# Packing four 32-row experts into one step of a mixture of experts, with modulation after the transposes and part of the last sums on TensorE

**Profile.** One profiled execution on the slowest core, in us unless ns is written; L12 is line 12 of the kernel. 1 busy time (PEld: TensorE's weight loads), 2 busy tenths in 40 slices (PEclk: granted clock), 3 DMA queues, 4 the chain that ended last, 5 costly groups with the idle time before them and its releaser, 6 DMA issues. The chain is left out here.

```text
span 1666.4 us, 23171 instructions
## 1 busy us (share of the span) xinstructions
PE 1436.1 (86%) x9368; PEld 742.4 (45%) x9368; DVE 726.3 (44%) x1087; ACT 372.7 (22%) x737; POOL 396.1 (24%) x429
## 2 busy tenths in 40 slices
PE   3999999998999897669979996288899999999970
PEld 0635457456454453335879543233343343231330
DVE  2258556854555754872847645511111111010117
ACT  3200211222344444612432122010111111010103
POOL 0000000351765765742547100000000000000005
PEclk9899999998999998889988998599999999999995
DMA  9633300004960000137020403799999999999537
GB/s 365 239 135 127 114 0 0 1 0 139 349 225 1 0 1 10 39 91 91 13 76 34 165 0 110 322 428 427 427 426 409 424 427 428 429 427 427 231 151 302
DMA packets 110131, 333.75 MB, mean 200 GB/s; under 512 B 41759, under 2 KB 74814, under 8 KB 94661
## 3 DMA queue, kind: packets, MB, share of 16 engines
q1 hardware_dynamic: 91130, 297.16, 45.7%
q0 software_dynamic: 5968, 21.50, 3.4%
q10 hardware_dynamic: 12928, 13.63, 2.7%
HBM read 278.00 MB, written 54.27 MB: 199 GB/s over the span
## 5 line engine op out<-in xcount | busy, mean ns | idle before, releaser
L2726 PE MATMUL psum<-arena 128*32 128x512 f32 (+2 forms) x2352 | 482.6, 606 | 22.5 <-DMA arena<-in_expert_w_gate 7.0
L2726 PEld LDWEIGHTS psum<-arena 128*32 128x32 f32 (+2 forms) x2352 | 151.7, 128 | 323.8 <-issue 320.0
L828 PE MATMUL psum<-arena 128*128 128x512 f32 (+1 forms) x416 | 167.1, 558 | 1.0 <-DVE arena L280 1.0
L923 POOL TENSOR_TENSOR arena<-arena 128x512 f32<-128x512 f32 x112 | 145.4, 1321 | 90.7 <-DVE arena L941 67.4
L2658 DVE TENSOR_TENSOR arena<-arena,psum 128x512 f32<-128x512 f32 x20 | 13.8, 688 | 319.6 <-PE psum L2726 319.6
L2566 POOL DMA_INDIRECT arena<-normed_rows,arena x21 | 19.9, 945 | 514.0 <-PE psum L2717 458.8
L405 DVE TENSOR_REDUCE q_hl<-psum 128x1 fp32r<-128x1280 f32 x64 | 94.6, 1479 | 73.1 <-PE psum L397 73.1
L828 PEld LDWEIGHTS psum<-arena 128*128 128x128 f32 x416 | 79.0, 193 | 88.6 <-issue 80.7
L990 ACT ACTIVATE arena<-psum 128x512 f32<-128x512 f32 x160 | 86.7, 598 | 79.3 <-PE psum L1037 79.3
L2669 DVE SCALAR_TENSOR_TENSOR small<-psum,small,arena 128x512 f32<-128x512 f32 x40 | 28.2, 746 | 137.3 <-PE psum L2726 137.3
L835 PE MATMUL psum<-arena 128*128 128x512 f32 (+1 forms) x256 | 84.8, 487 | 0.0
(11 more groups left out here) (391 smaller groups left out, 1864.4 us busy)
## 6 DMA issues: line engine op xcount, KB each, us to landing
arena<-in_expert_w_gate SPq DMA_DIRECT2D x32, 2048.0 KB, 27.0
arena<-in_expert_w_up SPq DMA_DIRECT2D x32, 2048.0 KB, 26.6
arena<-in_expert_w_down SPq DMA_DIRECT2D x32, 2048.0 KB, 23.0
expert_out<-small SPq DMA_DIRECT2D x1, 28672.0 KB, 87.1
arena<-in_mod_w SPq DMA_DIRECT2D x24, 1024.0 KB, 5.9
expert_out<-small ACTq DMA_DIRECT2D x20, 512.0 KB, 10.3
arena<-in_w_in SPq DMA_DIRECT2D x2, 3072.0 KB, 11.0
arena<-in_x SPq DMA_DIRECT2D x8, 512.0 KB, 13.8
```

Source lines behind the costliest of these rows:

```text
L828: last = nc.tensor.matmul(b[:, 0:nt], w[:, k, i * P:(i + 1) * P], hT[:, k, t0:t0 + nt], **flags)
L923: nc.gpsimd.tensor_tensor(acc[:, p % 2, b], acc[:, p % 2, b], pT[:, order2(p, j, b) % 8], ALU.add).then_inc(s2_add, 1)
L2726: last = nc.tensor.matmul(psum[c:c + m, bank, :], lhs[:, k, c:c + m], w.rearrange("p (k f) -> p k f", k=n)[:, k, cols], start=k == 0, stop ...
```

**Timings so far.**

| what | value |
|---|---|
| median of 3 runs | 1667.18 us (1666.46 to 1671.0) |
| the profiled execution's own time | 1668.96 us |
| its span in the trace | 1666.4 us |
| mean granted TensorE clock | 0.935 of full speed |
| PE busy | 1436.1 us (86%) |
| DVE busy | 726.3 us (44%) |
| POOL busy | 396.1 us (24%) |
| first product of `w_in` starts (L828) | 63.99 us |
| 32 small matmuls that turn the modulation rows (L783) | 6.98 us, from 43.16 |
| first expert product (L2726) starts | 1086.87 us |
| the last load of an expert's weights is issued | 1584.71 us |
| last expert product ends | 1617.81 us |

**Reference program.**

```python
h_l = rms_norm(x, norm1_g) * (1 + sc1_l) + sh1_l        # sc1, sh1: columns of silu(c) @ mod_w + mod_b
h_c = rms_norm(ctx, norm1_g) * (1 + sc1_c) + sh1_c      # the same with c_ctx in place of c
... = split_cols(h_l @ w_in, IN_SIZES)                  # and h_c @ w_in for the context
...
x = x + g1_l * (concatenate([conv_out_l, gdn_out_l, attn_l]) @ w_out)
h2_l = rms_norm(x, norm2_g) * (1 + sc2_l) + sh2_l
# top group, then top 2 of its 8 experts for each token
def expert_block(args):
    xe, e = args
    h = jax.nn.silu(xe @ w_gate[e]) * (xe @ w_up[e])
    return h @ w_down[e]
...
x = x + g2_l * y                                        # y: the two weighted rows of each token, added
return rms_norm(x, final_norm_g)
```

**Patch.** Four things are changed. In stage 1 the tokens are transposed between the slices of the modulation product and copied out plain; scale and shift are applied in place afterwards, by DVE and ACT for the latent tokens and by POOL for the context, and the first product of `w_in` waits for them one k at a time. The bias of the modulation enters as a matmul with ones, ACT copies half of the first row, and the rows are turned into columns by transposes in place of matmuls. In the last stage TensorE adds x1 and both rows for tiles 0, 2 and 4 in PSUM with matmuls by the identity, POOL pairs the rows of tiles 5 and 6 where it did 5, 6 and 7, and the tiles are finished in the order 1, 0, 3, 2, 5, 4, 7, 6. The third is in the table of blocks: two blocks of 64 + 32 + 32 rows (ranks 20, 28, 29 and 21, 30, 31) become one of 64 + 64 (ranks 20, 21) and one of 4 x 32 (ranks 28 to 31), and a product with a part of 32 or 96 rows is done wholly in pieces of 32. The fourth is the order of the blocks.

```diff
--- before.py
+++ after.py
@@ -34,10 +34,10 @@
 BLOCKS6 = ([((0, P, 0),), ((0, P, 0),), ((0, 96, 0), (96, 32, 22)), ((0, P, 1),), ((0, 32, 1), (32, 96, 6))]
            + [((0, P, r),) for r in (2, 3, 4)]
            + [((0, 96, 7 + i), (96, 32, 23 + i)) for i in range(5)]
-           + [((0, 64, r), (64, 64, r + 1)) for r in (12, 14, 16, 18)]
-           + [((0, 64, 20 + i), (64, 32, 28 + 2 * i), (96, 32, 29 + 2 * i)) for i in range(2)]
+           + [((0, 64, r), (64, 64, r + 1)) for r in (12, 14, 16, 18, 20)]
+           + [((0, 32, 28), (32, 32, 29), (64, 32, 30), (96, 32, 31))]
            + [((0, P, 5),)])
-ORDER6 = (8, 15, 13, 11, 16, 0, 1, 9, 12, 2, 5, 14, 3, 4, 10, 18, 6, 17, 7)
+ORDER6 = (9, 12, 14, 10, 0, 16, 8, 2, 1, 13, 5, 11, 15, 3, 17, 4, 6, 18, 7)
 LOOP_BLOCK = 19
 
 
...
@@ -264,21 +265,16 @@
                 kind, i, j, e = jobs[n]
                 if e != me:
                     continue
-                if n == 0 or n == 1:
-                    eng.wait_ge(s_colv, 2)
                 eng.wait_ge(s_pj, n + 1)
                 b = jbank(n)
                 done = s_pja if e == "A" else s_pjd
                 if kind == "xT":
                     a0, na = GROUPS[i]
-                    w = 1 if i == 0 else 0
                     dst, src = hT[:, j, a0 * P:(a0 + na) * P], b[:, 0:na * P]
                     if e == "A":
-                        nc.scalar.activation(dst, src, ACT.Identity, bias=colB1[:, j, w:w + 1],
-                                             scale=colA1[:, j, w:w + 1]).then_inc(done, 1)
+                        nc.scalar.activation(dst, src, ACT.Copy).then_inc(done, 1)
                     else:
-                        nc.vector.tensor_scalar(dst, src, colA1[:, j, w:w + 1], colB1[:, j, w:w + 1],
-                                                ALU.mult, ALU.add).then_inc(done, 1)
+                        nc.vector.tensor_copy(dst, src).then_inc(done, 1)
                     continue
                 if kind == "gg":
                     if n >= 28:
@@ -310,6 +306,20 @@
                 else:
                     nc.vector.tensor_copy(dst, src).then_inc(done, 1)
 
+        MODULATED = {"D": (0, 2, 4, 6, 7), "A": (1, 3, 5)}
+
+        def modulated(eng, me):
+
+            eng.wait_ge(s_colv, 2)
+            eng.wait_ge(s_pja, evacuated(23, "A"))
+            eng.wait_ge(s_pjd, evacuated(23, "D"))
+            for k in MODULATED[me]:
+                v = hT[:, k, LC:]
+                if me == "A":
+                    nc.scalar.activation(v, v, ACT.Identity, bias=colB1[:, k, 0:1], scale=colA1[:, k, 0:1]).then_inc(s_modA, 1)
+                else:
+                    nc.vector.tensor_scalar(v, v, colA1[:, k, 0:1], colB1[:, k, 0:1], ALU.mult, ALU.add).then_inc(s_modD, 1)
+
         def bump(eng, s, ins, n):
 
             ins.then_inc(s, 1)
@@ -444,19 +454,19 @@
 
             def bias_in(g):
                 if g:
-                    sp.wait_ge(s_modrow, g)
-                sp.dma_start(modb[0:2, :], drow(mod_b[0:1, g * 2048:(g + 1) * 2048], 2)).then_inc(s_modb, 16)
+                    sp.wait_ge(s_slice, KT * (g - 1) + 1)
+                sp.dma_start(modb[0:1, :], mod_b[0:1, g * 2048:(g + 1) * 2048]).then_inc(s_modb, 16)
 
             def x_in(a):
                 src = ctx_in[0, a * P:(a + 1) * P, :] if a < NCT else x[0, (a - NCT) * P:(a - NCT + 1) * P, :]
                 sp.dma_start(xin[:, a, :], src).then_inc(s_x[a], 16)
 
             bias_in(0)
-            for s in range(5):
+            for s, rows in enumerate(((0, 1), (2, 3), (4, 5, 6), (7, 8, 9))):
                 slice_in(s)
-                x_in(2 * s)
-                x_in(2 * s + 1)
-            for s in range(5, 8):
+                for a in rows:
+                    x_in(a)
+            for s in range(4, 8):
                 slice_in(s)
             wv = w_in.rearrange("a (k p) n -> p (a k) n", p=P)
             sp.dma_start(wB[:, :, C_GV - C_AB:], wv[:, :, C_GV:C_Z]).then_inc(s_w12b, 16)
...
+            pool.wait_ge(s_pja, evacuated(23, "A"))
+            pool.wait_ge(s_pjd, evacuated(23, "D"))
+            for k in range(KT):
+                v = hT[:, k, 0:LC]
+                nc.gpsimd.tensor_scalar(v, v, colA1[:, k, 1:2], colB1[:, k, 1:2], ALU.mult, ALU.add).then_inc(s_modC, 1)
             pool.wait_ge(s_tapt, 1)
             for v in (cvg[:, :, 0:15], cvg[:, :, 15 + L:30 + L]):
                 nc.gpsimd.memset(v, 0.0)
@@ -531,6 +549,8 @@
             act.wait_ge(s_pads, 1)
             nc.scalar.activation(cS, cT, ACT.Silu).then_inc(s_cs, 1)
             for a in range(TA):
+                if a == 6:
+                    evac_jobs(act, "A", 0, 8)
                 act.wait_ge(s_x[a], 16)
                 if a:
...
-            evac_jobs(act, "A", 0, J_QKV)
+            evac_jobs(act, "A", 8, 24)
+            act.wait_ge(s_slice, KT)
+            for j in range(2, 4):
+                last = nc.scalar.activation(modrow[0:2, j * 512:(j + 1) * 512], psum[32 * j:32 * j + 2, 0, :], ACT.Copy)
+            last.then_inc(s_row2, 1)
+            modulated(act, "A")
+            evac_jobs(act, "A", 24, J_QKV)
             for m in range(6):
                 n = J_QKV + 3 * m
                 evac_jobs(act, "A", n, n + 2)
@@ -598,15 +624,12 @@
         def _(dve):
             def mod_rows(g):
                 dve.wait_ge(s_slice, 8 * (g + 1))
-                dve.wait_ge(s_modb, 16 * (g + 1))
                 if g:
                     dve.wait_ge(s_cols, g)
                 if g == 2:
                     dve.wait_ge(s_gates, 16)
-                for j in range(4):
-                    last = nc.vector.tensor_tensor(modrow[0:2, j * 512:(j + 1) * 512],
-                                                   psum[32 * j:32 * j + 2, g, :],
-                                                   modb[0:2, j * 512:(j + 1) * 512], ALU.add)
+                for j in range(4 if g else 2):
+                    last = nc.vector.tensor_copy(modrow[0:2, j * 512:(j + 1) * 512], psum[32 * j:32 * j + 2, g, :])
                 last.then_inc(s_modrow, 1)
 
             def mod_cols(g):
@@ -630,10 +653,10 @@
                 dve.wait_ge(s_rstd, g + 1)
                 for a in range(a0, a0 + na):
                     nc.vector.tensor_scalar(xin[:, a, :], xin[:, a, :], rstd[:, a:a + 1], None, ALU.mult).then_inc(s_xn, 1)
+                evac_jobs(dve, "D", KT * g, KT * (g + 1))
             mod_rows(0)
             mod_cols(0)
-            dve.wait_ge(s_colv, 2)
-            evac_jobs(dve, "D", 0, 24)
+            modulated(dve, "D")
             dve.wait_ge(s_tapt, 1)
             nc.vector.tensor_copy(dwT, psum[:, 3, 64:64 + 2 * CW].rearrange("p (m j) -> p m j", m=2))
             nc.vector.tensor_copy(gwT, psum[:, 3, 128:128 + 6 * SW].rearrange("p (m j) -> p m j", m=6)).then_inc(s_tapv, 1)
...
@@ -761,11 +784,16 @@
         def _(pe):
             def mod_slice(s):
                 g, kt = divmod(s, KT)
+                if kt == 0:
+                    pe.wait_ge(s_modb, 16 * (g + 1))
+                    for j in range(4):
+                        nc.tensor.matmul(psum[32 * j:32 * j + 2, g, :], bias_one[0:1], modb[0:1, j * 512:(j + 1) * 512],
+                                         start=True, stop=False)
                 pe.wait_ge(s_ring[s % 3], 16 * (s // 3 + 1))
                 for j in range(4):
                     last = nc.tensor.matmul(psum[32 * j:32 * j + 2, g, :], cS[:, :, kt],
                                             ring[:, s % 3, j * 512:(j + 1) * 512],
-                                            start=kt == 0, stop=kt == KT - 1)
+                                            start=False, stop=kt == KT - 1)
                 last.then_inc(s_slice, 1)
 
             def mod_columns(g):
...
-                                                start=True, stop=True)
+                        last = nc.tensor.transpose(psum[:, 3, o:o + 2], cols, ident[0:2, 0:2])
                 last.then_inc(s_cols, 1)
 
             pe.wait_ge(s_cs, 1)
             pe.wait_ge(s_id, 16)
-            for s in range(8):
-                mod_slice(s)
+            def transposes(g):
+                a0, na = GROUPS[g]
+                pe.wait_ge(s_xn, a0 + na)
+                for k in range(KT):
+                    job_ready(pe, KT * g + k)
+                    for a in range(a0, a0 + na):
+                        last = nc.tensor.transpose(jbank(KT * g + k)[:, (a - a0) * P:(a - a0 + 1) * P],
+                                                   xin[:, a, k * P:(k + 1) * P], ident)
+                    last.then_inc(s_pj, 1)
+
+            for g, slices in enumerate(((0, 1, 2), (3,), (4, 5))):
+                for s in slices:
+                    mod_slice(s)
+                transposes(g)
+            mod_slice(6)
+            mod_slice(7)
             mod_columns(0)
             pe.wait_ge(s_tap, 32)
             pe.wait_ge(s_colv, 2)
...
@@ -822,6 +858,10 @@
                             i_ = 2 * (n - J_Z - 4)
```

(108 more changed lines are left out.)

**Forecast.** The prediction took start, experts and tail all to lie on the path that sets the end, with DMA engines full until 1540 us: 12 + 30 + 7 = 49 us less, so 1618 us, 8 times in 10 between 1603 and 1633.

**Outcome.** Faster: a run takes 2.5% less time than it did.

The change makes the kernel faster: 1627.05 us (median; 1624.35 to 1628.24) beside 1668.61 us for the kernel before on the same chip, a ratio of 0.9748 with a 95% interval of 0.9728 to 0.9769. That is 41.6 us less. The span of the profiled execution is 1625.7 us beside 1666.4, 40.7 us less, at a mean granted clock of 0.937 beside 0.935.

What follows compares the result with a forecast made beforehand.

Steps and rivals of the forecast that it cites:

- start: Stage 1: transposes move into TensorE's waits for modulation weights, columns halve, scale and shift add some; 12 us gained.
- experts: Expert stage: ending mixed steps frees 53.5 us of TensorE, of which 30 us reach the end.
- tail: Last stage: DVE's sums fall from 13 to 8 passes, POOL's 16 gathers then set the end; 7 us gained.
- Mixed steps cost 53.5 us of TensorE: Expert stage: two steps of 64+32+32 rows cost 2 x (17.9 + 8.9) = 53.5 us more than in pieces of 32.
- The DMA hides the larger part: Expert stage: DMA engines are full at 429 GB/s until 1540 us, so not all 53.5 us come back; 30 taken.
- the last landing of weights: End of expert stage: no earlier than about 1568 us, some 15 us of products following, last product ending near 1583 us.
- The columns: Start: turning the modulation rows into columns, 6.98 us before, about halves.
- Scale and shift: Start: applied in place, they add some 4 us before the first product.
- The way to the other side: Expert stage: four-expert step holds eight of nine slots, queue stalls, later loads come late; 1675 us, slower 0.02.

**Why the prediction was right, and where its terms were off.**

The forecast was 1618 us, 49 us less than before, in a range of 1603 to 1633; the kernel took 1627.05 us, 41.6 us less. The direction and the parts were right; each of the three terms of the sum was off in size: start 12 us (measured 17), experts 30 (20), tail 7 (4). That the total was off by no more than 7.4 us is in part luck, since the start's 5 us too few stood against 10 and 3 too many.

**The main cause of the gain has two halves of about equal size.** In the start, the tokens' transposes now fill the time in which TensorE waits for slices of the modulation weights, and the rows of the modulation are turned into columns in 1.16 us: the first product of `w_in` starts 17.8 us earlier and the first expert product still 17.1 us. In the experts, no step mixes pieces of 64 and of 32 rows any more. With start and tail alone changed, the kernel was 20.7 us faster; with only the pieces of mixed steps made 32 rows wide in the kernel before, 19.4 us; together 40.1. The expert stage, from its first product to the end of its last, took 530.9 us before, 530.7 with start and tail alone changed, 511.0 with the narrow pieces alone and 511.2 after. So the whole gain of the experts is the end of mixed widths; the step of four experts and the new order together gave nothing beyond it.

**Mixed steps cost 53.5 us of TensorE: right.** The forecast priced a step with pieces of 64 + 32 + 32 rows at 31.76 and 15.88 us (gate with up, and down) against 13.87 and 7.00 in pieces of 32, twice. With the weights' loads cut to half their bytes, the narrow pieces alone saved 55.0 us by medians, and the expert stage fell from 510.3 to 456.8 us, by 53.5. The mechanism is in the rate: one slice k of the contraction in gate or up costs 31.76 / 16 = 1.985 us with pieces of 64 + 32 + 32, and 13.87 / 16 = 0.867 us with four pieces of 32, where one undivided product over all 128 rows costs 13.74 / 16 = 0.859. 1.985 is more than twice 0.867, as if the piece of 64 and the pieces of 32 never ran side by side and each change of width cost something more; no run here takes the two apart. The Trainium skill, page TensorEngine Tiling (Array Packing), section Key Properties, says that changing the tiling mode drains the TensorE, and that different tiles can work in parallel. The rows of this case agree, though they show the price and not the drain itself.

**The DMA hides the larger part: right, but the forecast hid too little.** It said that the engines are full at 429 GB/s until TensorE lags, so that the saved time turns into waits for weights. That happened: TensorE's busy time in expert products fell by 46.7 us and its idle time ahead of them rose by 27.0. With full loads the narrow pieces took 20 of their 53.5 us off the stage. The step that failed is the size of the rest: the forecast put the last landing of weights near 1568 us, 15 us of products behind it, and the last product's end near 1583 us without the gain of the start, which is 35 us, and then rounded these down to 30 for the twelve loads of the step of four experts. Two things were wrong in it. The first is an addition: 1540 us and the 36 us of transfers that it counted behind that make 1576, not 1568. With the start's 17 us taken off, 1576 becomes 1559 and 1568 becomes 1551, and the DMA fell idle near 1558. The second is what stands behind the last load: 23 us and not 15. In the trace of the kernel after, the last wait for weights ends with a down load of the four-expert step, at 1537.02 us, and behind it stand 43.9 us to the end of the last product, 1580.92; the forecast looked only at the very last load.

**Start: right in kind, 5 us too small.** The forecast's own figures, 11.49 us of transposes moved and 3.5 of the columns less 4, make 11, and it took 12. The columns, the 32 small matmuls that turn the modulation rows, were priced at half of 6.98 us and took 1.16. With matmuls put back in place of the transposes there, in the kernel after, they took 6.06 us, the first product of `w_in` came 4.75 us later, and the kernel took 1634.67 us. That the higher clock left by the tokens' transposes does most of it, as I expected before that run, was wrong: the matmuls began at a clock of 1.00, and it fell to 0.50 within them. By an estimate from their first ten records, 0.09 us each, 1.8 us of the difference are the kind and number of the records and 3.1 the fall, which the short transposes escape. Scale and shift were priced at 4 us ahead of the first product; 0.97 us stood ahead of it, since the product waits for them one k at a time.

**Tail: right in kind, 3 us too large.** The forecast had DVE's load fall and the 16 gathers on POOL set the end. DVE's busy time fell, from 32.36 us in the last 43 us of the kernel before to 22.50 in the last 40 us of the kernel after. From the last product to the last gather's end there are 25.7 us after and 26.1 before, so the time of the gathers is still there. But the end comes 16 us behind them, and in that time it is DVE that is busy nearly throughout. Windows of the kernel after (the third busy time is DVE's):

```profile
1607.00:1625.70 18.70, 0.84 (x2) 0.01 (x1) 14.93 (x17) 7.13 (x16) 5.15 (x2) 0.66 0.75 303
```

From the last gather to DVE's last operation there are 16.0 us after and 19.4 before, and these 3.4 us are nearly all that the tail gained. DVE's first sum came 15.5 us behind the last product and not 12.2 as before, since the tile that is finished first is now the second to be gathered. With the gathers issued in the order of use it came at 12.4 us, and the end did not move (1627.53 us): DVE then waited 4.46 us for a sum of POOL, which stands behind all sixteen gathers in POOL's order.

**The way to the other side did not come about.** The forecast's strongest rival was that the queue stands still behind the step of four experts, for 1675 us. The loads of the loop do wait for products (they are issued at 1524.64, 1531.53, 1546.50 and 1547.86 us), but the DMA share stays at 0.94 and 0.86 in the windows from 1530 to 1560 us. Nor did the step of four experts show a price in the sum: the stage took 511.2 us with it and with the new order, and 511.0 without both. Left open: whether one of the two costs what the other gives, and whether the four-expert step would cost less at another place in the order; no run here took them apart.

**What to carry to other kernels.**

Keep all pieces of one accumulation in the same width: splitting a 64-row piece in two of 32 beside pieces of 32 cost nothing and more than halved the step's time on TensorE (31.76 us to 13.87). When TensorE is given time back in a stage where the DMA engines are full, count the bytes first: of 53.5 us saved in products 20 reached the end. And when you forecast the end of such a stage, count all that stands behind the last load that is waited for, not only what stands behind the last load of all: here these were 43.9 us and 23.

**What the runs showed of the hardware.**

- Products with column pieces of 64 + 32 + 32 took 1.985 us for one k, with 4 x 32 0.867 us, with 64 + 64 also 0.867 us (13.88 / 16), and undivided 0.859 us (13.74 / 16).
- In float32, sixteen conversions of a 2-row piece to columns took 6.06 us as matmuls (32 records) and 1.16 us as transposes (16 records).
- TensorE's granted clock was at 0.50 of full speed while it ran only these small matmuls back to back (windows from 45.00 us on, with matmuls put back for the columns in the kernel after), so an engine that is busy in the records is not always granted the full clock. The transposes of tokens in the kernel before began at 0.50 and were at 1.00 from 57.50 us, with nothing else on TensorE since 51.50. The Trainium skill, page TensorE: Matmul & The Clock Gate, section Part 1: The HAM clock gate, has the two levels as 1.2 and 2.4 GHz. By that, 0.50 is the lower one, and the trace agrees with two levels (0.50 and 1.00 in undivided stretches).
- DVE's scale of 128 x 1024 took 1.28 us as a rule, and 3.18 us while POOL added two tiles of the same size. Once, in the kernel after (1611.49 us), it took its first input from PSUM while POOL added (from 1610.61 us for 2.99 us), and took 1.28 us. In the timeline of the kernel before:

```profile
1650.73 6.00 POOL L2589 TENSOR_TENSOR arena<-arena 128x1024 f32<-128x1024 f32 x2 [1.70 <-DMA arena<-expert_out,small]
...
1651.37 3.18 DVE L2708 SCALAR_TENSOR_TENSOR arena<-arena,small 128x1024 f32<-128x1024 f32 x1
```
